# Reordering the twelve products of a contraction row in a split-precision matmul: by feature tile, or by product

## The chip, the cores and the metric

The kernel runs on one core of a Trainium2 chip. The metric is the time on the device in microseconds (us), over whole executions of the program. Three runs of the kernel before are given, and one further execution was taken with the hardware profiler.

## The reference

Two transformer-like blocks run one after the other on 256 tokens of width 2048, in float32. The first has a gated linear attention over a context and a latent sequence, a Fourier branch, a gated merge and a squared-ReLU MLP of width 8192. The second has three convolution and pooling mixers and a convolutional gated MLP of width 2 x 5632. Most of the arithmetic is in products of activations with weight matrices:

```python
parts = split_proj(h @ w_in[i])
y = merge_branches(parts, o_lat, ..., w_fourier_out[i], w_gla_out[i], w_out[i])
x = x + gt2 * (jnp.square(jax.nn.relu(h2 @ w_mlp_in[i])) @ w_mlp_out[i])
...
u = h @ w_in_2
y = jnp.concatenate([y_a, y_b, y_c], axis=-1) @ w_out_2
up = causal_depthwise_conv(h @ w_up, conv_w) + conv_b
x = x + rms_norm((silu(gate) * val) @ w_down, norm_ffn_post_2)
```

## The kernel before

**Weights.** SP brings the weight matrices from memory in slots of 128 x 2048 numbers (1 MB) into `raw`. Each slot is worked on in two pieces of 128 x 1024. For a piece ScalarE writes `whi` (line 254), the weight rounded to the fp32r type, and VectorE writes `wlo` (line 263), what is left over. `whi` and `wlo` are rings of four pieces. The activations are kept as such pairs too: `hh` and `hl`, `mh` and `ml`, `oh` and `ol`, `yfh` and `yfl`.

**Products.** A product of weight and activation is the sum of three: high with high, low weight with high activation, and high weight with low activation. `feature_piece` issues them where the result is wanted with the features on the partitions. A block of 128 x 128 weights is loaded into TensorE for each matmul and 256 tokens are streamed past it. A piece holds two contraction rows of 128 (`k`), and each has four feature tiles of 128 columns (`t`). So a piece is 2 x 4 x 3 = 24 matmuls, and each matmul has its own weight load. The four tiles lie in `acc[i]`, two of 256 numbers in each 2 KB bank of PSUM; the first matmul on a bank at the first row carries `start`, and the others accumulate. One group of the second block has pieces of four rows with two tiles each (`w=NT`).

**Groups.** `mm_feature` runs the pieces of one group of four feature tiles; for 16 contraction rows these are 8 pieces or 192 matmuls. TensorE waits for `lo_n` ahead of each piece, that is, for VectorE's `wlo`; the last matmul of a piece counts up `used`, on which ScalarE waits before it overwrites that ring place. `acc[0]` and `acc[1]` take turns, and the vector and scalar engines empty one while the other fills.

**Other matmuls in fp32r.** `token_piece` (lines 315 to 317) has the tokens on the partitions: the activations are the loaded blocks and 512 columns of weights are streamed, again three matmuls in a row for one result. `mm_lr` (lines 367 to 369) is a small projection: it loads blocks of only 64 columns, streams 256 tokens, and changes between two results after each three matmuls. Plain float32 matmuls (line 352 and the small ones) are left as they are.

Of the kernel before, what the change touches and what calls it, by code (L numbers as in the profile page):

```python
# [4 lines left out]
P = 128  # L5
D = 2048
NT = 256
# [82 lines left out]
def build(nc, ins, out):  # L90
# [5 lines left out]
    with ctx:  # L96
        def sb(name, shape, dt=f32):
            return ctx.enter_context(nc.sbuf_tensor(name, shape, dt))
# [15 lines left out]
        whi = sb("whi", [P, 8 * GC + 16], f32r)[:, 4:8 * GC + 4].rearrange("p (r n) -> p r n", r=4)  # L114
        wlo = sb("wlo", [P, 8 * GC + 16], f32r)[:, 4:8 * GC + 4].rearrange("p (r n) -> p r n", r=4)
# [63 lines left out]
        acc = [ctx.enter_context(nc.psum_tensor(f"acc{i}", [P, 4 * NT], f32)) for i in range(2)]  # L179
# [105 lines left out]
        def feature_piece(pe, st, i, hi, lo, k0, nkt=KT, w=GC):  # L285

            r = st.p % 4
            pe.wait_ge(S["lo_n"], st.p + 1)
            for k in range(2 * GC // w):
                kt = k0 + k  # L290
                for t in range(w // P):
                    dst = acc[i][:, t * NT:(t + 1) * NT]
                    cols = slice(k * w + t * P, k * w + (t + 1) * P)
                    begin = kt == 0 and t % 2 == 0
                    nc.tensor.matmul(dst, whi[:, r, cols], hi[:, kt, :], start=begin, stop=False,  # L295
                                     skip_group_check=True)
                    nc.tensor.matmul(dst, wlo[:, r, cols], hi[:, kt, :], start=False, stop=False,  # L297
                                     skip_group_check=True)
                    last = nc.tensor.matmul(dst, whi[:, r, cols], lo[:, kt, :], start=False,  # L299
                                            stop=kt == nkt - 1, skip_group_check=True)  # L300
            last.then_inc(S["used"], 1)
            st.p += 1

# [24 lines left out]
        def mm_feature(pe, st, i, hi, lo, frees, nkt=KT, w=GC, ready=None, free=None, each=None):  # L328

            if free:  # L330
                pe.wait_ge(*free)
                st.f[i] += frees
            else:
                acc_wait(pe, st, i, frees)
            for k0 in range(0, nkt, 2 * GC // w):
                if ready and k0 % 4 == 0:
                    ready(k0 // 4)
                if each:
                    each(k0)
                feature_piece(pe, st, i, hi, lo, k0, nkt, w)  # L340
# [1396 lines left out]
        def _(pe):  # L1737
# [45 lines left out]
            def tick(count):  # L1783
                for _ in range(count):
                    f, j = divmod(ticks[0], 8)
                    ticks[0] += 1
                    i = (f + 1) % 2
                    if j == 0:
                        acc_wait(pe, st, i, 1)
                    if f < 2:  # L1790
                        token_piece(pe, st, i, 2 * j, None)
                    else:
                        feature_piece(pe, st, i, hh, hl, 2 * j)
# [356 lines left out]
```

## Time and profile before

| | |
|---|---|
| median of three runs | 2585.36 us (2585.33 to 2587.22) |
| profiled execution, time | 2586.47 us |
| its span | 2584.7 us |
| TensorE matmul busy | 2533.3 us, 98% |
| TensorE weight load busy | 2379.1 us |
| VectorE busy | 1669.4 us, 65% |
| ScalarE busy | 1141.4 us, 44% |
| memory traffic | 547.90 MB, mean 212 GB/s |

The profiled execution's own time is 1.8 us above its span, and 1.1 us above the median. Matmuls are pipelined: one is recorded for some 0.28 us while the next starts after less than half of that. So the sum of their durations tells little, and the distance from one start to the next is what to read.

### The profile page before, as it was taken

How to read it: one execution, taken by the hardware profiler on the slowest of the kernel's cores; microseconds unless marked ns; L12 is line 12 of the kernel's file. 1: busy time of each engine (PE TensorE's matmuls, PEld its weight loads, DVE VectorE, ACT ScalarE, POOL GpSimd, SP SyncE). 2: the span in 40 equal slices, each digit the busy share in tenths (PEclk: the TensorE clock that was granted, in tenths of full speed). 3: DMA queues.
4: the chain of work that ended last, by engine and by line, in shares of the span. 5: the costliest groups of instructions: out<-in, count | busy, mean ns of one | idle time of the engine just before them, and what ended most of it. 6: DMA issues, size and time to landing. Idle time of an engine off the chain costs nothing.

```text
span 2584.7 us, 42715 instructions
## 1 busy us (share of the span) xinstructions
PE 2533.3 (98%) x18976; PEld 2379.1 (92%) x18976; DVE 1669.4 (65%) x2016; ACT 1141.4 (44%) x1311; POOL 11.2 (0%) x24
## 2 busy tenths in 40 slices
PE   6999999999998999999999999999999999999998
PEld 3688799999998999999999999999899889988997
DVE  5366666677787755555545579776667557764775
ACT  3422555544445434434434552054445444443554
POOL 0000000000000000000000000000000000000000
PEclk8999999999999999999999999999999999999999
DMA  9966565587875755555555555455455555555543
GB/s 401 371 241 231 213 225 198 212 300 289 303 288 195 289 184 196 184 192 194 184 193 193 183 181 178 147 180 177 149 181 196 195 182 193 192 184 194 186 175 128
DMA packets 77224, 547.90 MB, mean 212 GB/s; under 512 B 8848, under 2 KB 8976, under 8 KB 12272
## 3 DMA queue, kind: packets, MB, share of 16 engines
q1 hardware_dynamic: 74304, 533.53, 56.9%
q0 software_dynamic: 2448, 11.14, 1.1%
q8 instruction: 149, 2.44, 0.4%
q10 hardware_dynamic: 288, 0.50, 0.1%
q14 instruction: 35, 0.29, 0.0%
HBM read 539.90 MB, written 5.24 MB: 211 GB/s over the span
## 4 chain that ended last, share of the span: by engine, by line
PE 96%; DMA 1%; DVE 1%; ACT 1%; issue 1%; SPq 0%; DVEq 0%; ACTq 0%
PE acc L295 23%; PE acc L299 23%; PE acc L297 23%; PE acc L315 5%; PE acc L316 5%; PE acc L317 5%; PE acc L352 4%; DMA raw<-in_w_mod 1%; PE mp L382 1%; PE mp L315 1%; PE mp L317 1%; PE mp L316 1%; PE mp L441 0%; DVE macc L426 0%; PE mp L1857 0%
## 5 line engine op out<-in xcount | busy, mean ns | idle before, releaser
L263 DVE TENSOR_TENSOR wlo<-raw,whi 128x1024 fp32r<-128x1024 f32 x779 | 942.3, 1223 | 679.4 <-ACT whi L254 678.1
L254 ACT ACTIVATE whi<-raw 128x1024 fp32r<-128x1024 f32 x779 | 818.3, 1058 | 1180.9 <-PE acc L299 881.3
L295 PE MATMUL acc<-hh,whi 128*128 128x256 f32 x3360 | 940.1, 280 | 5.5 <-issue 5.5
L299 PE MATMUL acc<-hl,whi 128*128 128x256 f32 x3360 | 941.6, 280 | 0.0
L297 PE MATMUL acc<-hh,wlo 128*128 128x256 f32 x3360 | 934.7, 278 | 0.0
L295 PEld LDWEIGHTS acc<-hh,whi 128*128 128x128 f32 x3360 | 635.5, 189 | 10.6 <-issue 8.9
L299 PEld LDWEIGHTS acc<-hl,whi 128*128 128x128 f32 x3360 | 632.0, 188 | 0.0
L297 PEld LDWEIGHTS acc<-hh,wlo 128*128 128x128 f32 x3360 | 630.3, 188 | 0.5
L299 PE MATMUL acc<-ml,whi 128*128 128x256 f32 x1536 | 430.4, 280 | 0.0
L295 PE MATMUL acc<-mh,whi 128*128 128x256 f32 x1536 | 426.6, 278 | 0.0
L297 PE MATMUL acc<-mh,wlo 128*128 128x256 f32 x1536 | 426.5, 278 | 0.0
L295 PEld LDWEIGHTS acc<-mh,whi 128*128 128x128 f32 x1536 | 290.5, 189 | 0.3 <-issue 0.2
L299 PEld LDWEIGHTS acc<-ml,whi 128*128 128x128 f32 x1536 | 288.4, 188 | 0.0
L297 PEld LDWEIGHTS acc<-mh,wlo 128*128 128x128 f32 x1536 | 287.3, 187 | 0.1
L426 DVE SCALAR_TENSOR_TENSOR macc<-raw,csl,macc 128x512 f32<-128x512 f32 x240 | 180.2, 751 | 8.0
L316 PE MATMUL acc<-wlo,dh 128*128 128x512 f32 x328 | 129.9, 396 | 0.0
L317 PE MATMUL acc<-whi,dl 128*128 128x512 f32 x328 | 129.5, 395 | 0.0
L315 PE MATMUL acc<-whi,dh 128*128 128x512 f32 x328 | 129.4, 395 | 0.0
L352 PE MATMUL acc<-hf,raw 128*128 128x256 f32 x512 | 112.8, 383 | 4.1 <-ACT hf L991 4.1
L352 PEld LDWEIGHTS acc<-hf,raw 128*128 128x128 f32 x512 | 98.4, 192 | 18.0 <-issue 4.4
L1659 DVE SCALAR_TENSOR_TENSOR up<-um,par,up 128x255 f32<-128x255 f32 (+1 forms) x176 | 73.3, 479 | 25.3 <-ACT up L1014 24.5
L315 PE MATMUL acc<-whi,hh 128*128 128x512 f32 x192 | 79.5, 414 | 0.0
(332 smaller groups left out, 2213.1 us busy)
## 6 DMA issues: line engine op xcount, KB each, us to landing
raw<-in_w_in SPq DMA_DIRECT2D x98, 1024.0 KB, 4.9
raw<-in_w_mod SPq DMA_DIRECT2D x96, 1024.0 KB, 5.7
raw<-in_w_up SPq DMA_DIRECT2D x88, 1024.0 KB, 4.8
raw<-in_w_mlp_in SPq DMA_DIRECT2D x64, 1024.0 KB, 4.8
raw<-in_w_mlp_out SPq DMA_DIRECT2D x64, 1024.0 KB, 4.8
raw<-in_w_down SPq DMA_DIRECT2D x44, 1024.0 KB, 4.8
raw<-in_w_out SPq DMA_DIRECT2D x32, 1024.0 KB, 4.9
raw<-in_w_fourier_out SPq DMA_DIRECT2D x8, 1024.0 KB, 5.5
```

The costliest lines, as they stand in the source:

```text
L254: nc.scalar.activation(ring(whi, xh, st.p), raw_slot(k)[:, 2 * GC * j:2 * GC * (j + 1)], ACT.Copy)\
L263: nc.vector.tensor_tensor(ring(wlo, xl, st.p), raw_slot(k)[:, 2 * GC * j:2 * GC * (j + 1)], ring(whi, xh, st.p).bitcast(f32), ALU.subtract ...
L295: nc.tensor.matmul(dst, whi[:, r, cols], hi[:, kt, :], start=begin, stop=False, skip_group_check=True)
L297: nc.tensor.matmul(dst, wlo[:, r, cols], hi[:, kt, :], start=False, stop=False, skip_group_check=True)
L299: last = nc.tensor.matmul(dst, whi[:, r, cols], lo[:, kt, :], start=False, stop=kt == nkt - 1, skip_group_check=True)
L315: nc.tensor.matmul(dst, hi[:, kt, t0:t0 + P], whi[:, r, cols], start=kt == 0, stop=False)
L316: nc.tensor.matmul(dst, hi[:, kt, t0:t0 + P], wlo[:, r, cols], start=False, stop=False)
L317: last = nc.tensor.matmul(dst, lo[:, kt, t0:t0 + P], whi[:, r, cols], start=False, stop=kt == nkt - 1)
L352: last = nc.tensor.matmul(acc[i][:, t * NT:(t + 1) * NT], raw_slot(k)[:, j * GC + t * P:j * GC + (t + 1) * P], h[:, kt, :], start=kt == 0 ...
L382: last = nc.tensor.matmul(rows[32 * t:32 * t + 32, :], cv[:, 4 * s + t, :], raw_slot(k)[:, t * GC:(t + 1) * GC], start=s == 0, stop=s == 3)
L426: ins = nc.vector.scalar_tensor_tensor(macc[:, g % 2, :], part, csl[:, kt:kt + 1], macc[:, g % 2, :], ALU.mult, ALU.add)
L1659: last = nc.vector.scalar_tensor_tensor(y, um[:, t, 0:NT - sh], par[:, ds(col, 1)], y, ALU.mult, ALU.add)
```

## The change

In `feature_piece` the loop over the feature tiles is moved inside the loop over the three products. Before, tile 0 got its three products, then tile 1, and so on. Now the four tiles of a contraction row get high-high, then the four get low-high, then the four get high-low. The matmuls, their operands and their weight loads are the same ones; so are the waits ahead of a piece and the count behind it. The line numbers behind it are smaller by 4, and all the feature matmuls now stand on line 293.

```diff
             for k in range(2 * GC // w):
                 kt = k0 + k
-                for t in range(w // P):
-                    dst = acc[i][:, t * NT:(t + 1) * NT]
-                    cols = slice(k * w + t * P, k * w + (t + 1) * P)
-                    begin = kt == 0 and t % 2 == 0
-                    nc.tensor.matmul(dst, whi[:, r, cols], hi[:, kt, :], start=begin, stop=False,
-                                     skip_group_check=True)
-                    nc.tensor.matmul(dst, wlo[:, r, cols], hi[:, kt, :], start=False, stop=False,
-                                     skip_group_check=True)
-                    last = nc.tensor.matmul(dst, whi[:, r, cols], lo[:, kt, :], start=False,
-                                            stop=kt == nkt - 1, skip_group_check=True)
+                for part, moving in ((whi, hi), (wlo, hi), (whi, lo)):
+                    for t in range(w // P):
+                        last = nc.tensor.matmul(acc[i][:, t * NT:(t + 1) * NT],
+                                                part[:, r, k * w + t * P:k * w + (t + 1) * P], moving[:, kt, :],
+                                                start=kt == 0 and t % 2 == 0 and part is whi and moving is hi,
+                                                stop=kt == nkt - 1 and moving is lo, skip_group_check=True)
             last.then_inc(S["used"], 1)
             st.p += 1
```

First place: TensorE in the MLP of the first block, where `w_mlp_out` meets the hidden activations `mh` and `ml`. These are seven matmuls of before.

```order
L299 MATMUL acc1<-ml,whi 128x256
L295 MATMUL acc1<-mh,whi 128x256
L297 MATMUL acc1<-mh,wlo 128x256
L299 MATMUL acc1<-ml,whi 128x256
L295 MATMUL acc1<-mh,whi 128x256
L297 MATMUL acc1<-mh,wlo 128x256
L299 MATMUL acc1<-ml,whi 128x256
```

The same place of the change; a row with x4 stands for four matmuls, one to each feature tile.

```order
L293 MATMUL acc1<-ml,whi 128x256 x4
L293 MATMUL acc1<-mh,whi 128x256 x4
L293 MATMUL acc1<-mh,wlo 128x256 x4
L293 MATMUL acc1<-ml,whi 128x256 x4
L293 MATMUL acc1<-mh,whi 128x256 x4
L293 MATMUL acc1<-mh,wlo 128x256 x4
```

The cycle of three is now a cycle of twelve: an operand stays for four matmuls, or eight for `mh`, and the place of the result changes at each matmul.

Second place: TensorE in the input projection of the second block, at the end of the last group of four tiles and the start of the group of two (`w=NT`). Before:

```order
L295 MATMUL acc1<-hh,whi 128x256
L297 MATMUL acc1<-hh,wlo 128x256
L299 MATMUL acc1<-hl,whi 128x256
L295 MATMUL acc0<-hh,whi 128x256
L297 MATMUL acc0<-hh,wlo 128x256
L299 MATMUL acc0<-hl,whi 128x256
```

And of the change:

```order
L293 MATMUL acc1<-hh,whi 128x256 x4
L293 MATMUL acc1<-hh,wlo 128x256 x4
L293 MATMUL acc1<-hl,whi 128x256 x4
L293 MATMUL acc0<-hh,whi 128x256 x2
L293 MATMUL acc0<-hh,wlo 128x256 x2
L293 MATMUL acc0<-hl,whi 128x256 x2
```

In the group of two tiles the cycle is six matmuls long, and the two tiles lie in one bank.

## Rows read from the trace of the kernel before

**Rows 1.** The page: TensorE's, VectorE's and ScalarE's busy time, and the chain that ended last

```profile
PE 2533.3 (98%) x18976; PEld 2379.1 (92%) x18976; DVE 1669.4 (65%) x2016; ACT 1141.4 (44%) x1311; POOL 11.2 (0%) x24
...
PE 96%; DMA 1%; DVE 1%; ACT 1%; issue 1%; SPq 0%; DVEq 0%; ACTq 0%
```

**Rows 2.** Windows of TensorE: length, busy time (instructions), granted clock, DMA share, GB/s

```profile
920.00:1520.00 600.00, 600.00 (x5195) 1.00 0.54 190
1860.00:2010.00 150.00, 150.00 (x1276) 1.00 0.51 184
```

**Rows 3.** Groups by line and form: count, busy us and mean ns, idle time before

```profile
L263 DVE TENSOR_TENSOR wlo<-raw,whi 128x1024 fp32r<-128x1024 f32 x779 | 942.3, 1223 | 679.4 <-ACT whi L254 678.1
L254 ACT ACTIVATE whi<-raw 128x1024 fp32r<-128x1024 f32 x779 | 818.3, 1058 | 1180.9 <-PE acc L299 881.3
...
L299 PE MATMUL acc<-hl,whi 128*128 128x256 f32 x3360 | 941.6, 280 | 0.0
L299 PE MATMUL acc<-ml,whi 128*128 128x256 f32 x1536 | 430.4, 280 | 0.0
L299 PE MATMUL acc<-ol,whi 128*128 128x256 f32 x128 | 35.9, 280 | 0.0
L299 PE MATMUL acc<-yfl,whi 128*128 128x256 f32 x128 | 35.9, 280 | 0.0
```

**Rows 4.** Timeline of TensorE from 1099.99 us: start, duration, line, operation

```profile
1099.99 0.28 PE L295 MATMUL acc<-mh,whi 128*128 128x256 f32 x1
...
1101.04 0.28 PE L295 MATMUL acc<-mh,whi 128*128 128x256 f32 x1
1101.15 0.28 PE L297 MATMUL acc<-mh,wlo 128*128 128x256 f32 x1
1101.26 0.28 PE L299 MATMUL acc<-ml,whi 128*128 128x256 f32 x1
1101.38 0.28 PE L295 MATMUL acc<-mh,whi 128*128 128x256 f32 x1
...
1102.42 0.28 PE L295 MATMUL acc<-mh,whi 128*128 128x256 f32 x1
```

**Rows 5.** Timeline of TensorE from 1899.78 us, in the second block's MLP

```profile
1899.78 0.28 PE L295 MATMUL acc<-hh,whi 128*128 128x256 f32 x1
1899.90 0.28 PE L297 MATMUL acc<-hh,wlo 128*128 128x256 f32 x1
1900.01 0.28 PE L299 MATMUL acc<-hl,whi 128*128 128x256 f32 x1
1900.13 0.28 PE L295 MATMUL acc<-hh,whi 128*128 128x256 f32 x1
...
1902.25 0.28 PE L295 MATMUL acc<-hh,whi 128*128 128x256 f32 x1
```

**Rows 6.** Instructions of line 367 (`mm_lr`), and line 295's weight loads from 1100 us

```profile
L367 PEld LDWEIGHTS acc<-hh,whi x16: 133/134/135, 235.9 to 246.6; 128*64 128x64 f32 x16
L367 PE MATMUL acc<-hh,whi x16: 277/280/283, 236.1 to 246.7; 128*64 128x256 f32 x16
L367 PE MATMUL acc<-ch,whi x16: 279/279/282, 236.5 to 247.0; 128*64 128x256 f32 x16
...
L295 PEld LDWEIGHTS acc<-mh,whi x145: 188/189/190, 1099.9 to 1149.8; 128*128 128x128 f32 x145
```

**Rows 7.** Timeline of TensorE in `token_piece`, first and last of thirteen matmuls

```profile
2059.64 0.39 PE L315 MATMUL acc<-whi,dh 128*128 128x512 f32 x1
...
2062.43 0.40 PE L315 MATMUL acc<-whi,dh 128*128 128x512 f32 x1
```

**Rows 8.** Timeline of TensorE in the first block, line 295's first and eleventh

```profile
335.98 0.28 PE L295 MATMUL acc<-hh,whi 128*128 128x256 f32 x1
...
339.51 0.28 PE L295 MATMUL acc<-hh,whi 128*128 128x256 f32 x1
```

## The prediction

> **What bounds the kernel now.** I read the page first. Matmuls are recorded on TensorE for 98% of the span, and 96% of the chain that ended last is TensorE [rows 1]. So whatever changes the distance between matmuls changes the time, one for one. The other engines are no bound: VectorE needs 1.223 us and ScalarE 1.058 us for a piece [rows 3], while 24 matmuls at 0.1155 us last 2.77 us. Even with every matmul 5% closer, VectorE would have more than half of its time free of this work.
>
> Next I read windows in stretches that hold almost nothing but feature matmuls. From 920 to 1520 us there are 5,195 in 600 us, which is 0.1155 us from start to start. From 1860 to 2010 us there are 1,276 in 150 us, 0.1176 us. The granted clock is 1.00 in both, the 2.4 GHz level [rows 2]. So the same form of instruction, without a wait, at the same clock, runs at two distances. That is the finding on which the rest stands, and the reader should look at it before anything else: the distance is not a constant of the form.
>
> The timeline shows the inside of the two. In the faster one seven triples take 1102.42 - 1099.99 = 2.43 us, 0.3471 each. The steps are not equal: from line 295 to 297 and from 297 to 299 it is mostly 0.11, and from 299 to the next 295 it is 0.12 [rows 4]. At two decimals the excess of the third step is between 0.005 and 0.01. I take 0.006, so the steps are about 0.1137, 0.1137 and 0.1197. In the slower one seven triples take 1902.25 - 1899.78 = 2.47 us, 0.3529 each, and the three steps are 0.12, 0.11 and 0.12, equal within the resolution [rows 5]. The lines, tiles and forms are the same. I call the first the short rhythm and the second the even rhythm.
>
> The third step, which is the long one of the short rhythm, is the only one that changes the result tile. It also goes back from the low activation to the high one, and it loads the next tile's high weight behind this tile's high weight. The change alters how often each of the three happens.
>
> **The change, part by part.** Nothing is added or removed. There are 3,360 + 1,536 + 128 + 128 = 5,152 triples [rows 3], so 15,456 matmuls with as many weight loads; they make 1,288 contraction rows of twelve. Everything therefore hangs on the mean distance after the change.
>
> Waits: the wait ahead of a piece and the count behind it stay where they are, at every 24th matmul. The first matmul of a piece still needs both `whi` and `wlo`, and the last is still a read of `whi`, so the rings are freed at the same point. No DMA and no queue is passed. I cost all of this at nothing. The cover is VectorE's and ScalarE's free time in each piece, above 1.5 us; without it each of the 644 pieces (15,456 / 24) would pay for lateness directly. In the group of two tiles (`w=NT`, 96 of the pieces' matmuls in all) the cycle is six instead of twelve; at any of the distances below it is worth less than 0.4 us.
>
> Distance: what twelve matmuls in the new order cost stands in no row, so I bound it from both sides by the nearest.
>
> The lower end is the cheap step of the short rhythm, 0.1137 us. If nine or ten of twelve steps cost that, the kernel gains. The upper end is the dear step, 0.1197 us on all twelve.
>
> Between them are three observations of other orders. In the even rhythm, which is the same order in another state, it is 0.1176 [rows 2]. In `mm_lr` the order of the three is another, and the result changes at each third. Line 367 starts at 236.1 and at 246.7 for one result, fifteen rows of six matmuls later, and at 236.5 and 247.0 for the other. That is 10.6 / 90 and 10.5 / 90, a mean of 0.1172 [rows 6]. Its weight loads are of 64 columns and take 134 ns where the others take 189 [rows 6], and still the matmuls stand no closer. So it is not the weight load that sets the even rhythm. In `token_piece` twelve steps of 512 columns take 2.79 us, 0.2325 each or 0.1163 for each 256 columns [rows 7]. In the first block ten triples after a break take 339.51 - 335.98 = 3.53 us, 0.353 each, the slower distance too [rows 8].
>
> I conclude that the even rhythm is what fp32r matmuls do in general, and the short one is a special state that this cycle of three falls into. A cycle in which the operand stays for four matmuls has no reason to keep it. I choose the mean of the even rhythm and `mm_lr`, 0.1174 us, since in neither of the two does a long step stand out.
>
> The sum. The seven groups behind 1858 us already run at the slower distance: 7 x 64 x 3 = 1,344 matmuls. So do short stretches after each break in the first block; I put them at 600, an estimate, since stretches like that of [rows 8] show there again and again, mostly a few triples long. That leaves 15,456 - 1,344 - 600, about 13,500, which go from 0.1155 to 0.1174: 13,500 x 0.0019 = 26 us. From the profiled 2586.5 us this gives 2612 us; the median of the runs is 1.1 us lower, so I say 2611. With 0.1172 it would be 2608, with 0.1177 it would be 2615.
>
> **The rivals.**
>
> *No change.* The three steps could belong to what is streamed while which weight is loaded: high activation beside the low weight, high beside high weight, low beside high weight. In the new order these pairs come four times each in a row of twelve, as before, so the mean stays 0.1157 and the time 2585 us. The two rhythms speak against it, since they show the same pairs at other distances; for it speaks that the short rhythm may come back whatever the order is.
> The Trainium skill has a rule with the same result: "TensorE: Matmul & The Clock Gate", section Back-to-back issue gap, takes the gap of one matmul behind another from its columns and the clock alone, N / 2.4 + 2.5 ns, so the order of tiles would not matter. An estimate by it for 256 columns is 109 ns; the trace has 115.5 and 117.6 at one clock, so this case does not follow it closely.
>
> *Faster.* If the dear step is the one back from the low activation to the high one, it comes once in twelve steps and not four times. Of the 1,125 rows of twelve in the short rhythm (13,500 / 12) each would save 3 x 0.006 = 0.018 us, 20 us in all: 2565 us. If none stays dear and the slow stretches join, it is 1,125 x 4 x 0.006 = 27 and 1,344 x (0.1177 - 0.1137) = 5 more, 2553 us. For it speaks that the step stands in the rows. Against it: in the even rhythm and in `mm_lr` a change between low and high is not dear.
>
> *Slower by twice as much.* If the dear step is the change of the result tile, it comes twelve times in twelve and not four times: 1,125 x 8 x 0.006 = 54 us, 2639 us. It decides from the point where the mean distance is above 0.118. Against it: `mm_lr` changes the result at every third matmul and shows no third step, and the even rhythm does not either.
>
> **How the numbers follow.** The even rhythm or something close to it, 2600 to 2618 us, gets 0.38. Twice as slow, 2619 to 2642, gets 0.12. No change gets 0.24, and faster gets 0.26, most of it at 2560 to 2578. A difference under 0.2% of the time, 5 us, can hardly be told from none here. So slower 0.50, same 0.24, faster 0.26. The likeliest is 2611 us, with a range of its own of 2600 to 2618. Since cases of both signs hold the chance, the whole range goes from 2560 to 2632 us; it leaves out the far end of the twofold case and the far end of the faster one, about 0.15 together.
>
> **What the profile of the changed kernel would show.** From 920 to 1520 us, where only feature matmuls run, the forecast wants about 5,110 matmuls instead of 5,195; 5,195 would be no change, 5,260 or more the faster rival, 5,020 the twofold one. The timeline of one contraction row should show twelve steps of 0.11 to 0.12 without one that stands out. A dear step only at the first of twelve speaks for the step between activations; dear steps everywhere speak for the result tile. The stretch that now runs at 0.1176, some 150 us long, should not change. The count of pieces, VectorE's and ScalarE's busy time and the granted clock should stay. I would be wrong if the order of twelve has a short state of its own, which no row can show or exclude, or if TensorE begins to wait for `lo_n` at the pieces.

## The result, and the profile after

The changed kernel takes 2625.14 us (median of 4 runs, 2623.48 to 2626.88) beside 2585.35 us for the kernel before (4 runs, 2584.14 to 2587.22). The ratio is 1.0155 with a 95% interval of 1.0142 to 1.0167: 1.55% slower, 39.8 us. The profiled execution took 2623.96 us, with a span of 2622.2 us, 37.5 us longer than before.

The page of the kernel after has the same chain and the same work beside it; these lines answer to [rows 1, 3].

```profile
PE 2571.8 (98%) x18976; PEld 2417.0 (92%) x18976; DVE 1669.8 (64%) x2016; ACT 1140.3 (43%) x1311; POOL 11.2 (0%) x24
...
PE 96%; DVE 2%; ACT 1%; DMA 1%; issue 1%; SPq 0%; DVEq 0%; ACTq 0%
...
L263 DVE TENSOR_TENSOR wlo<-raw,whi 128x1024 fp32r<-128x1024 f32 x779 | 942.6, 1223 | 712.5 <-ACT whi L254 711.1
L254 ACT ACTIVATE whi<-raw 128x1024 fp32r<-128x1024 f32 x779 | 817.1, 1057 | 1216.1 <-PE acc L293 917.9
```

VectorE and ScalarE are as busy as before to within 1.1 us. Their idle time on these two lines has grown by 33 and 35 us. ScalarE's ends mostly with TensorE (917.9 us of it, 881.3 before), and VectorE's with ScalarE's `whi`. They wait longer for TensorE; nothing new waits on them.

The windows of TensorE (columns as in [rows 2]) show where the time is. The first two answer to [rows 2]. The second starts later than 1860 us, since the groups behind the break now begin later.

```profile
920.00:1520.00 600.00, 600.00 (x5097) 1.00 0.52 186
1910.00:2040.00 130.00, 130.00 (x1096) 1.00 0.51 186
2160.00:2260.00 100.00, 100.00 (x843) 1.00 0.51 180
876.00:914.00 38.00, 38.00 (x321) 1.00 0.71 261
```

And the last stretch in the kernel before:

```profile
2160.00:2260.00 100.00, 100.00 (x868) 1.00 0.54 191
```

From 920 to 1520 us the distance has gone from 0.1155 to 0.1177 us. From 1910 to 2040 us it is 0.1186, where the even rhythm of before had 0.1176. At 2160 us it has gone from the short rhythm to 0.119. A window counts the two or three matmuls that lie across its edges, so a short one reads a little low: 100 / (843 - 2) is 0.1189, and 100 / (868 - 2) is 0.1155. The last window, inside the first block, is 38 / (321 - 2) = 0.1191 in the same way. So the slower of the two new distances is not confined to the second block. Over the whole trace some 8,100 matmuls stand at 0.1178 and some 6,700 at 0.1189. Of these 4,032 are in the second block's MLP, and the others in stretches ahead of it. The granted clock is 1.00 in all these windows.

The sum over the kernel: the second block's MLP has 14 groups of 192 feature matmuls behind the first of its token products, 2,688 in all, and they lose 0.0034 us each, 9 us. The 1,344 in the stretch that had the even rhythm lose 0.0011 each, 1.5 us. The other 11,424 stand 0.1181 apart on average in the trace, breaks left out, where they stood 0.1157; that is 0.0024 each, 27 us. Together this is the 37.5 us. By kind of loss instead of by place: some 13,100 matmuls lose the 0.0022 between the short rhythm and 0.1178, 29 us, and some 6,700 lose 0.0011 more, 7 us.

One contraction row of the second block's MLP in the timeline after. Four matmuls of one kind are merged into a row here; columns are start, duration, line and operation.

```profile
1899.52 0.64 PE L293 MATMUL acc<-hh,whi 128*128 128x256 f32 x4
1900.00 0.63 PE L293 MATMUL acc<-hh,wlo 128*128 128x256 f32 x4
1900.47 0.64 PE L293 MATMUL acc<-hl,whi 128*128 128x256 f32 x4
1900.95 0.64 PE L293 MATMUL acc<-hh,whi 128*128 128x256 f32 x4
...
1902.38 0.40 PE L293 MATMUL acc<-hh,whi 128*128 128x256 f32 x2
```

Two rows of twelve take 1902.38 - 1899.52 = 2.86 us, 0.1192 a matmul. In the first of them the three groups of four take 0.48, 0.47 and 0.48 us. The merged rows hide how the steps differ inside a row. Averaged over the 70 rows of twelve that start between 2160 and 2260 us, the first step (high-low back to high-high), the third and the eleventh take 0.122 to 0.123 us, six others 0.117 to 0.118, two inside low-high 0.119, and the one from low-high to high-low 0.116. So steps do stand out in this row, in more places than the first. No wait, no idle time and no other engine is in it.

### The profile page after: what moved, and what is told of

Read it like the earlier page. It is cut to its first block, busy times and chain, and to the rows that moved or that the text cites. A ratio compares the mean times of both kernels' runs of the same rounds, so it can differ in the third digit from the quotient of the medians.

```text
span 2622.2 us, 42715 instructions
## 1 busy us (share of the span) xinstructions
PE 2571.8 (98%) x18976; PEld 2417.0 (92%) x18976; DVE 1669.8 (64%) x2016; ACT 1140.3 (43%) x1311; POOL 11.2 (0%) x24
## 4 chain that ended last, share of the span: by engine, by line
PE 96%; DVE 2%; ACT 1%; DMA 1%; issue 1%; SPq 0%; DVEq 0%; ACTq 0%
PE acc L293 69%; PE acc L311 5%; PE acc L312 5%; PE acc L313 5%; PE acc L348 4%; PE mp L378 1%; PE mp L311 1%; PE mp L313 1%; PE mp L312 1%; DMA raw<-in_w_mod 1%; PE mp L437 0%; PE mp L505 0%; DVE macc L422 0%; PE mp L1853 0%; PE mp L1805 0%
## 5 line engine op out<-in xcount | busy, mean ns | idle before, releaser
L254 ACT ACTIVATE whi<-raw 128x1024 fp32r<-128x1024 f32 x779 | 817.1, 1057 | 1216.1 <-PE acc L293 917.9
L293 PE MATMUL acc<-hh,whi 128*128 128x256 f32 x3360 | 541.8, 282 | 5.5 <-issue 5.5
L293 PE MATMUL acc<-hl,whi 128*128 128x256 f32 x3360 | 536.8, 281 | 0.0
L293 PE MATMUL acc<-hh,wlo 128*128 128x256 f32 x3360 | 534.2, 281 | 0.0
L293 PEld LDWEIGHTS acc<-hh,whi 128*128 128x128 f32 x3360 | 460.8, 188 | 10.7 <-issue 8.9
L293 PEld LDWEIGHTS acc<-hh,wlo 128*128 128x128 f32 x3360 | 458.7, 190 | 0.0
L293 PEld LDWEIGHTS acc<-hl,whi 128*128 128x128 f32 x3360 | 454.8, 189 | 0.0
L293 PE MATMUL acc<-mh,whi 128*128 128x256 f32 x1536 | 244.6, 280 | 0.0
L293 PE MATMUL acc<-ml,whi 128*128 128x256 f32 x1536 | 243.9, 280 | 0.0
L293 PE MATMUL acc<-mh,wlo 128*128 128x256 f32 x1536 | 243.2, 281 | 0.0
L293 PEld LDWEIGHTS acc<-mh,whi 128*128 128x128 f32 x1536 | 208.6, 188 | 0.2
```

The source lines that it names most:

```text
L254: nc.scalar.activation(ring(whi, xh, st.p), raw_slot(k)[:, 2 * GC * j:2 * GC * (j + 1)], ACT.Copy)\
L293: last = nc.tensor.matmul(acc[i][:, t * NT:(t + 1) * NT], part[:, r, k * w + t * P:k * w + (t + 1) * P], moving[:, kt, :], start=kt == 0 a ...
```

## The experiments

All the kernels below keep every matmul, weight load and wait of a piece. The first seven only reorder its 24 matmuls. They share this form, and differ in the line that builds `steps`, a list of contraction row `k`, tile `t` and product `x` (0 is high-high, 1 low-high, 2 high-low). The runs were made in three batches, and each ratio is to the runs of before in its own batch (medians 2586.43, 2587.93 and 2586.12 us):

```diff
+            rows, tiles_n = 2 * GC // w, w // P
+            three = ((whi, hi), (wlo, hi), (whi, lo))
+            steps = [...]
+            for n, (k, t, x) in enumerate(steps):
+                kt, (part, moving) = k0 + k, three[x]
+                first = k0 == 0 and all(u // 2 != t // 2 for _, u, _ in steps[:n])
+                final = k0 + rows == nkt and all(u != t for _, u, _ in steps[n + 1:])
+                last = nc.tensor.matmul(acc[i][:, t * NT:(t + 1) * NT],
+                                        part[:, r, k * w + t * P:k * w + (t + 1) * P], moving[:, kt, :],
+                                        start=first, stop=final, skip_group_check=True)
```

### Each step to a new result

```diff
+            steps = [(k, j % tiles_n, j % 3) for k in range(rows) for j in range(3 * tiles_n)]
```

> The operands keep the cycle of three of the kernel before (high-high, low-high, high-low), but each matmul goes to the next feature tile: in a row of twelve, step j takes product j mod 3 and tile j mod 4. So the result changes at every matmul, as in the change, while the cycle of streamed operands is that of before. Theory A (the short rhythm is a state of the cycle of three in the operands, the result's place is free): about 0.1156 us from start to start, 2585 us. Theory B (a change of the result tile is what costs): like the change or above, 0.1178 to 0.1195 us, 2620 to 2640 us. Theory C (any order but that of before falls back to the even rhythm): 0.1172 to 0.1178 us, 2608 to 2616 us.

Measured: 2585.73 us, ratio 1.000 (0.999 to 1.0009). The result changes at every matmul, as often as in the change, and it costs nothing. The timeline at 2200 us:

```profile
2200.13 0.28 PE L296 MATMUL acc<-hh,whi 128*128 128x256 f32 x1
2200.24 0.28 PE L296 MATMUL acc<-hh,wlo 128*128 128x256 f32 x1
2200.35 0.28 PE L296 MATMUL acc<-hl,whi 128*128 128x256 f32 x1
2200.47 0.28 PE L296 MATMUL acc<-hh,whi 128*128 128x256 f32 x1
```

The steps are 0.11, 0.11 and 0.12, those of [rows 4], with the dear one behind the low activation. Theory A held. Theory B falls: the change of result has no price here. Nor has the weight tile, which changes with the result. The bank changes at every second matmul, as in the change, and that costs nothing here either.

### Rotated

```diff
+            steps = [(k, t, x) for k in range(rows) for t in range(tiles_n) for x in (1, 2, 0)]
```

> Tile by tile as before, but the three products of a tile are low-high, high-low, high-high. The cycle of operands along TensorE is the same cycle of three as before; only the point at which the result changes has moved from behind the low activation to between the two high ones. Theory A (operands alone): short rhythm, 2585 us, with the dear step of 0.119 us still behind the low activation, now inside a tile. Theory B (result tile): short rhythm, the dear step now where the result changes, behind high-high. Theory C (any other order): even rhythm, 2608 to 2616 us.

Measured: 2601.39 us (2596.24 to 2608.46), ratio 1.0067 (1.0045 to 1.0088). It is none of the three values. Windows of TensorE in it:

```profile
1000.00:1500.00 500.00, 500.00 (x4248) 1.00 0.52 187
2160.00:2260.00 100.00, 100.00 (x868) 1.00 0.51 184
```

From 1000 to 1500 us it has the even rhythm, 500 / 4248 = 0.1177, and at 2160 us the short one, 0.1155 after the two at the edges. The kernel before had the short rhythm in both places. So the same cycle of operands can run in either rhythm for hundreds of microseconds, and which one it is can change at a break, where other matmuls or a wait stand between two stretches. The runs of this kernel spread over 12 us, those of before beside it over 7. Where it has the short rhythm, the timeline reads:

```profile
2199.83 0.28 PE L296 MATMUL acc<-hh,wlo 128*128 128x256 f32 x1
2199.94 0.28 PE L296 MATMUL acc<-hl,whi 128*128 128x256 f32 x1
2200.06 0.28 PE L296 MATMUL acc<-hh,whi 128*128 128x256 f32 x1
2200.18 0.28 PE L296 MATMUL acc<-hh,wlo 128*128 128x256 f32 x1
```

The step from high-low to high-high is 0.12 as before, now inside one tile. (Two decimals are coarse here: the other two steps of these four rows read 0.11 and 0.12. Averaged over 2160 to 2260 us the three are 0.1133, 0.1191 and 0.1142, in the order of the rows.) So the dear step has moved with the operands and not with the result.

### The order of the small projection

```diff
+            steps = [(k, t, x) for k in range(rows) for t in range(tiles_n) for x in (0, 2, 1)]
```

> Tile by tile as before, but the three products of a tile in the order of the small projection: high-high, high-low, low-high. It is a cycle of three too, with the low activation once in it, but run through the other way round. If any cycle of three in the operands finds the short rhythm (theory A, wide form), it is 0.1156 us from start to start and about 2585 us. If only the cyclic sequence of before does (theory A, narrow form), it is the even rhythm, 0.1172 to 0.1178 us, 2608 to 2616 us. If the result tile mattered (theory B) it would be 2585 us, since the results change where they did before.

Measured: 2601.29 us, ratio 1.0054 (1.0039 to 1.0069). As with the rotated one, both rhythms are in it: 0.1177 from 1000 to 1500 us, and the short one at 2160 us.

```profile
1000.00:1500.00 500.00, 500.00 (x4248) 1.00 0.53 186
2160.00:2260.00 100.00, 100.00 (x867) 1.00 0.54 195
```

Its timeline in the short rhythm:

```profile
2200.26 0.28 PE L296 MATMUL acc<-hh,whi 128*128 128x256 f32 x1
2200.38 0.28 PE L296 MATMUL acc<-hl,whi 128*128 128x256 f32 x1
2200.49 0.28 PE L296 MATMUL acc<-hh,wlo 128*128 128x256 f32 x1
...
2200.95 0.28 PE L296 MATMUL acc<-hh,whi 128*128 128x256 f32 x1
2201.07 0.28 PE L296 MATMUL acc<-hl,whi 128*128 128x256 f32 x1
2201.19 0.28 PE L296 MATMUL acc<-hh,wlo 128*128 128x256 f32 x1
```

The step from high-high to high-low is 0.12 both times; the one behind the low activation is 0.11 once and 0.12 once. Averaged over 2160 to 2260 us they are 0.1192 and 0.1142. In all three kernels the dear step of the short rhythm is the one at which a high weight follows a high weight (0.119). A low weight behind a high one takes 0.114, and a high one behind a low one 0.113. The step back from the low activation, on which my faster rival stood, is not dear in itself. Neither of the two expected times came, 2585 us for any cycle of three and 2608 to 2616 us for only that of before: this cycle finds the short rhythm too, but only in part of the kernel.

### Pairs, and six per result

```diff
+            steps = [(k, h + t, x) for k in range(rows) for h in range(0, tiles_n, 2) for x in range(3)
+                     for t in range(2)]
```

> By product as in the change, but over two feature tiles of one bank at a time: a cycle of six, in which the result changes at every matmul and the bank after six. Theory A (operands kept for longer than the cycle of three loses the short rhythm): even rhythm, 0.1172 to 0.1178 us, 2608 to 2616 us. Theory B (result tile): as the change, 2625 us. A further theory D (what costs in the change is the step from one bank to another, since its steps between tile 1 and tile 2 are its longest): bank changes are two in twelve instead of six, so nearly all of the loss comes back, 2590 to 2600 us.

```diff
+            steps = [(k, t, x) for t in range(tiles_n) for x in range(3) for k in range(rows)]
```

> Tile by tile, and in a tile both contraction rows of the piece by product: high-high twice, low-high twice, high-low twice. The result changes only at every sixth matmul, half as often as before; operands stay for two matmuls of different rows. Theory A: the cycle of three in the operands is gone, even rhythm, 2608 to 2616 us. Theory B (result tile): less than before, up to 2 x 2 x 0.006 us less in 24, 2578 to 2585 us. Theory D (bank): as before or slightly less.

Measured: 2616.18 us, ratio 1.0122 (1.0107 to 1.0137), and 2613.67 us, ratio 1.0117 (1.01 to 1.0134). The two have the same cycle of six in the kinds of operands. In the first the result changes at every matmul, in the second at every sixth. Their windows are alike; the first is of the pairs:

```profile
1000.00:1500.00 500.00, 500.00 (x4248) 1.00 0.51 185
2160.00:2260.00 100.00, 100.00 (x851) 1.00 0.51 183
```

and this of six per result:

```profile
1000.00:1500.00 500.00, 500.00 (x4248) 1.00 0.53 186
2160.00:2260.00 100.00, 100.00 (x852) 1.00 0.53 190
```

Both run at 0.1177 in both places, and no stretch of either trace shows the short rhythm. Theory A held (the pairs ended 0.2 us above its range). Keeping each kind for two matmuls takes away the short rhythm and little more. Theory D is not borne out either: the pairs change bank at every sixth matmul, a third as often as the change, and still lose 30 of its 40 us.

### A new bank at each step, and eight in a row

```diff
+            steps = [(k, t, x) for k in range(rows) for x in range(3)
+                     for t in ((0, 2, 1, 3) if tiles_n == 4 else (0, 1))]
```

> The change with its four tiles in the order 0, 2, 1, 3, so that the bank of the result changes at nearly every matmul instead of every second. Theory A (only the operands' sequence counts): as the change, 2620 to 2630 us, with stretches at 0.1178 and 0.1189. Theory D (bank): slower than the change by the price of four more bank changes in twelve, some 4 x 0.003 us in each of 1,288 rows, 2635 to 2645 us.

```diff
+            steps = [(k, t, x) for x in range(3) for k in range(rows) for t in range(tiles_n)]
```

> The change carried on over both contraction rows of a piece: eight high-high, eight low-high, eight high-low. Operand kinds are kept twice as long as in the change. Theory A with a graded price (the longer one kind is kept, the further from the short rhythm): as the change or slower, 2625 to 2640 us. If the price belongs to each switch between kinds, of which there are half as many as in the change: faster than the change, 2600 to 2620 us.

Measured: 2622.02 us, ratio 1.0131 (1.0113 to 1.0148), and 2622.33 us, ratio 1.0137 (1.012 to 1.0154). More changes of bank do not make the change slower, so theory D falls and theory A held. The new bank order has the two distances of the change, in these two windows in exchanged places: the change has 0.1177 from 1000 to 1500 us and 0.1189 at 2160, and this one, with bank changes at nearly every step,

```profile
1000.00:1500.00 500.00, 500.00 (x4208) 1.00 0.52 185
2160.00:2260.00 100.00, 100.00 (x852) 1.00 0.52 189
```

has 0.1188 and 0.1176. In its slower stretch the first four steps of a row are long and short in turn, 0.122 and 0.118, just as in the slower stretches of the change, though here all four change the bank and there only the long ones do. So cycles of twelve have two levels as well, both above the short rhythm. Eight in a row has two too:

```profile
1000.00:1500.00 500.00, 500.00 (x4243) 1.00 0.52 186
2160.00:2260.00 100.00, 100.00 (x841) 1.00 0.52 188
```

This is 0.1178, and 100 / (841 - 2) = 0.1192. Neither a clear price for each switch of kind nor one for each step without a switch comes out: its 2622 us lie between the ranges of the two theories, 2 us above the one and 3 us below the other.

### The weight rings not shifted

Here the order is that of before. Both rings are moved by four elements, 16 bytes in each partition.

```diff
-        whi = sb("whi", [P, 8 * GC + 16], f32r)[:, 4:8 * GC + 4].rearrange("p (r n) -> p r n", r=4)
+        whi = sb("whi", [P, 8 * GC + 16], f32r)[:, 0:8 * GC].rearrange("p (r n) -> p r n", r=4)
```

(and `wlo` in the same way)

> The order of before, with the two weight rings moved by 16 bytes in each partition (their first element at offset 0 of their allocation instead of offset 4). Nothing else differs. If the rhythm hangs on where the loaded weights and the streamed activations lie against each other in memory (theory E), the distances change: even rhythm or another, 2605 us or more. If it hangs on the sequence alone (theory A), 2585 us.

Measured: 2614.60 us, ratio 1.0103 (1.0088 to 1.0119). The same instructions in the same order lose 27 us against the 2587.93 us of before on that chip. Window, and seven rows of the timeline:

```profile
1000.00:1500.00 500.00, 500.00 (x4247) 1.00 0.52 185
```

```profile
1200.28 0.28 PE L295 MATMUL acc<-hh,whi 128*128 128x256 f32 x1
1200.39 0.28 PE L297 MATMUL acc<-hh,wlo 128*128 128x256 f32 x1
1200.51 0.28 PE L299 MATMUL acc<-hl,whi 128*128 128x256 f32 x1
1200.63 0.28 PE L295 MATMUL acc<-hh,whi 128*128 128x256 f32 x1
1200.74 0.28 PE L297 MATMUL acc<-hh,wlo 128*128 128x256 f32 x1
1200.86 0.28 PE L299 MATMUL acc<-hl,whi 128*128 128x256 f32 x1
1200.98 0.28 PE L295 MATMUL acc<-hh,whi 128*128 128x256 f32 x1
```

Two triples take 0.70 us. The steps are 0.11, 0.12 and 0.12: the second of a triple is now long too, and three steps take 3 x 500 / 4247 = 0.3532 us, where the short rhythm has 0.3471. Averaged over this window they are 0.1158, 0.1192 and 0.1183. So the longest step is here the high weight behind the low one: the rule of high behind high belongs to the short rhythm. No stretch of this trace shows that rhythm. Where the rings lie, then, decides whether the cycle of three finds it.

The shift also moves the place that ScalarE and VectorE write to. That they, and not the loads, make the difference is not borne out: in this window 969 matmuls start while neither `whi` nor `wlo` is being written, and they stand 0.1181 apart, no closer than the rest.

### The change, rings not shifted

This is the decisive run: the order of the change at the same place.

```diff
-        whi = sb("whi", [P, 8 * GC + 16], f32r)[:, 4:8 * GC + 4].rearrange("p (r n) -> p r n", r=4)
+        whi = sb("whi", [P, 8 * GC + 16], f32r)[:, 0:8 * GC].rearrange("p (r n) -> p r n", r=4)
```

(`wlo` in the same way, on top of the change)

> The change, with the weight rings moved by 16 bytes as in the run in which they are not shifted. Beside the same place with the order of before (2613 to 2616 us, even rhythm throughout), this gives the price of the order by itself where there is no short rhythm to lose. Theory A (most of the change's price is the lost short rhythm): within 10 us of 2615 us, 2612 to 2628 us. If the order had a price of its own of 40 us, it would be 2655 us.

Measured: 2613.05 us, ratio 1.0110 (1.0093 to 1.0127), where the order of before has 1.0103 (1.0088 to 1.0119). This is in theory A's range. At this place the two orders cost the same, within some 0.2%.

```profile
1000.00:1500.00 500.00, 500.00 (x4253) 1.00 0.53 186
2160.00:2260.00 100.00, 100.00 (x853) 1.00 0.54 190
```

It is 0.1176 in both places, and the slower level of 0.1189 occurs nowhere in this trace. So the order of the change is faster here than with the rings as they were, 1.0110 of before against 1.0155.

### Other places for the rings

Order of before; both rings 32 bytes in, both 48 bytes in, and the low ring alone back by 16 bytes.

```diff
-        whi = sb("whi", [P, 8 * GC + 16], f32r)[:, 4:8 * GC + 4].rearrange("p (r n) -> p r n", r=4)
+        whi = sb("whi", [P, 8 * GC + 16], f32r)[:, 8:8 * GC + 8].rearrange("p (r n) -> p r n", r=4)
```

> The order of before, both rings 32 bytes into their allocation instead of 16. Theory E (the place of the loaded weights against the streamed activations decides whether the cycle of three finds the short rhythm): if the place repeats every 32 bytes this is like offset 0, 0.1178 us and 2615 us; if it repeats every 16 or if only a start at offset 0 is bad, 2585 us. A place better than that of before would show less than 0.1156 us.

```diff
-        whi = sb("whi", [P, 8 * GC + 16], f32r)[:, 4:8 * GC + 4].rearrange("p (r n) -> p r n", r=4)
+        whi = sb("whi", [P, 8 * GC + 16], f32r)[:, 12:8 * GC + 12].rearrange("p (r n) -> p r n", r=4)
```

> The order of before, both rings 48 bytes into their allocation. Theory E with a period of 32 bytes: like offset 16, that is before, 2585 us. With a period of 64 bytes it is a fourth place and can be anything from 2570 to 2620 us. Theory without a place (sequence alone): 2585 us.

```diff
-        wlo = sb("wlo", [P, 8 * GC + 16], f32r)[:, 4:8 * GC + 4].rearrange("p (r n) -> p r n", r=4)
+        wlo = sb("wlo", [P, 8 * GC + 16], f32r)[:, 0:8 * GC].rearrange("p (r n) -> p r n", r=4)
```

> The order of before, only the ring of the low weights moved back by 16 bytes, the high ring as before. If the place of the high weights (two of three loads) sets the rhythm: near 2585 us, 0.1156. If all loads must have the same place: even rhythm, 2608 to 2616 us.

| rings at (bytes, high / low) | order of before: time | ratio | feature matmuls in 1000 to 1500 us | distance |
|---|---|---|---|---|
| 16 / 16 (before) | 2586.12 us | 1 | 4329 | 0.1155 |
| 0 / 0 | 2614.60 us | 1.0103 (1.0088 to 1.0119) | 4247 | 0.1177 |
| 32 / 32 | 2620.64 us | 1.0135 (1.0119 to 1.0150) | 4248 | 0.1177 |
| 48 / 48 | 2623.18 us | 1.0147 (1.0131 to 1.0162) | 4228 | 0.1183 |
| 16 / 0 | 2625.85 us | 1.0156 (1.0141 to 1.0171) | 4221 | 0.1185 |

(0 / 0 was run on another chip, beside 2587.93 us for before.) The windows of the last three rows, in their order:

```profile
1000.00:1500.00 500.00, 500.00 (x4248) 1.00 0.54 186
1000.00:1500.00 500.00, 500.00 (x4228) 1.00 0.53 186
1000.00:1500.00 500.00, 500.00 (x4221) 1.00 0.53 186
```

Of five places only that of before has the short rhythm, in any part of its trace. Moving one ring alone is the worst: at 16 / 0 the old order is as slow as the change is at 16 / 16. For 48 / 48 all three expectations missed: a period of 32 bytes and no effect of the place (2585 us each) are refuted, and the open range for a period of 64 bytes ended at 2620 us. For 16 / 0 both missed: the high ring's place does not decide alone, and the even rhythm at 2608 to 2616 us is not what came.

The rings at 32 / 32 have the distance of 0 / 0 between feature matmuls and are still 6 us slower by the medians. In the profiled executions the spans are 2.6 us apart, and the token products, which stream the weights from these rings, account for it: from 2045 to 2125 us 342 of them run, where at 0 / 0 it is 348. The small projection goes the other way at 16 / 0. The starts of its line 367 are 237.99 and 248.40 us there, 10.41 / 90 = 0.1157 us a matmul, where before they are 236.13 and 246.66, 0.1170. So one place is not best for every use of the weights.

No version beat the kernel before. The best is a tie, a new result at each step.

## Why the prediction was right, and where it was not

The direction and its reason were right, and the size was not: 26 us were forecast and 39.8 came. The whole range, 2560 to 2632 us, was wide enough to hold this, but 2625 us lies outside the likeliest range (2600 to 2618). It lies in the band of 2619 to 2642 us that the prediction gave 0.12, for a price of the result tile. Also, over all feature matmuls the mean distance is 0.1183 us, above the 0.118 from which the prediction would have let that rival decide. By the number alone the rival looks as good as the forecast; only the experiments tell them apart.

**What bounds the kernel** held: TensorE is 96% of the chain in both, and the whole difference is in the distance between feature matmuls.

**Waits at nothing** held. ScalarE and VectorE have the busy time of before and more idle time.

**The result tile** was priced at 0 in the forecast and was the rival at 2639 us. The run with a new result at each step shows its price at 0 in the cycle of three (ratio 0.999 to 1.0009), and the run with a new bank at each step shows none for the bank.

**The lost short rhythm** held, and it is shown, not only argued. A cycle of two of each kind loses it whatever the result does. And where the order of before has no short rhythm to lose, with the rings not shifted, the change costs 0.07%, within the intervals. The change took away a gain that hung on two things together: the cycle of three, and rings 16 bytes into their allocation.

**The mean distance** is the term of the sum that was mis-sized. I took 0.1174, between the even rhythm and the small projection, and got 26 us. The small projection was read from starts with one decimal; with two it is 10.53 / 90 = 0.1170, which would have put the sum lower still. The measured distance is 0.1177 or 0.1189, the first in most of the first block, the second in stretches of it and in the whole of the second block's MLP. At 0.1177 alone the sum is 13,500 x 0.0022 = 30 us. Most of the rest comes from a second, slower level of the cycle of twelve, for which the rows of before had no example: some 6,700 matmuls at 0.0011 more are 7 us. (The mean under the no-change rival, 0.1157, should have read 0.1155 for the short stretches; its time of 2585 us is not touched.)

**"The stretch that now runs at 0.1176 should not change"** was wrong: it went to 0.1186, or 0.1188 without the matmuls at the window's edges. I had taken the even rhythm for the floor to which everything falls.

**Twelve steps without one that stands out** was half right. In the slower level three of the twelve stand out by 0.004 to 0.005 us, and "dear steps everywhere" would have pointed at the result tile, wrongly.

**"The even rhythm is what fp32r matmuls do in general"** was too wide, for the same reason: with other places of the rings the same order runs at 0.1183 and 0.1185. It was also half wrong that the weight load has no part. Its length has none that [rows 6] would show (0.1170 with 64 columns; the same order with 128 columns has both 0.1177 and 0.1155); its place has one of 27 us and more.

**No change**, by pairs of what is streamed and what is loaded, is refuted as a rule, since the pairs were as often there and the time was not. The Trainium skill's rule that I set beside it, "TensorE: Matmul & The Clock Gate", section Back-to-back issue gap, gives N / 2.4 + 2.5 ns for an isolated matmul, and says that in a stream of weight loads and matmuls both set the spacing. The prediction left this out. The traces have 0.1155, 0.1177, 0.1183, 0.1185 and 0.1189 us for 256 columns with a load of 128 columns each, at a granted clock of 1.00, so columns and clock alone do not give the distance here.

**Faster** did not come. Its step, from the low activation to the high one, is not what was dear: in the order of the small projection the dear step of the short rhythm is from high-high to high-low, and the one behind the low activation takes 0.1142.

What stays open is why. No run tells whether the loaded weights meet the streamed activations, or each other, in the memory, nor why high behind high is the dear step, nor what picks the rhythm at a break, nor why the cycle of twelve has a slower level only with the rings at 16 bytes. The activations were not moved, and each kernel has one trace, so how often a place or an order finds a given rhythm is not known.

## What to carry to other kernels

Where matmuls stand back to back without a wait, read their distance over hundreds of them in several stages before you reorder them; if one form shows two distances at one clock, the faster one may be a state that the present order and the present addresses hold together, and any edit to either can lose it. Try an edit of the order together with a few shifts of the operands' places, as here only both together told that the order had no price of its own. A change of accumulation target at each matmul was free here, with four targets in two banks, so there is no reason to avoid it or seek it before measuring.

## What the runs showed of the hardware

- Sixteen bytes in the place of the weights are worth 1.0% of this kernel, 27 us, with the same instructions in the same order. The Trainium skill ("SBUF — State Buffer", section Door 1: The DMA port swizzle) has reads in lines of 16 bytes, at full speed for further reads in one line and with a penalty for a new one. By that alone a shift by one whole line would change nothing. The runs show an effect of just such a shift.
- The same stream of instructions has more than one steady distance, each held for hundreds of microseconds: 0.1155 and 0.1177 for the cycle of three, 0.1177 and 0.1189 for the cycle of twelve. It mostly changes at breaks (one stretch of the run in the order of the small projection changes from 0.1178 to 0.1155 near 662 us, where two groups meet without a gap), and for the rotated order the runs spread over 12 us.
- A weight load of 64 columns instead of 128 does not by itself bring matmuls to the short rhythm in this type: line 367's stand at 0.1170, with loads of 134 ns instead of 189 [rows 6]. At rings 16 / 0 the same line has 0.1157.
